# A diagonal recurrence spread over two engines, reordered gate products, shorter projection tiles

**Profile.** How to read it: one execution, slowest core, us unless ns; L and a number is a source line. 1 busy time by engine, 2 the same in 40 slices (tenths; PEclk the granted TensorE clock), 3 DMA queues, 4 the chain that set the end, 5 groups by cost and what they waited for, 6 DMA issues and landing times.

```text
span 818.3 us, 12775 instructions
## 1 busy us (share of the span) xinstructions
PE 778.5 (95%) x5231; PEld 700.7 (86%) x5231; DVE 497.5 (61%) x776; ACT 427.0 (52%) x588; POOL 247.0 (30%) x100
## 2 busy tenths in 40 slices
PE   7897899999999999999998989999999999999995
PEld 5796689999999999999986878888888888888974
DVE  6999634231122111128674754668899898898985
ACT  5662225344444444463743334356767588587673
POOL 5000024775875977479740000102020100000001
PEclk9999899999999999999998999999999999999998
DMA  9519036425535452474269202698999899889701
GB/s 369 159 52 67 9 103 259 161 103 199 193 124 206 159 202 104 174 245 147 103 233 335 123 28 95 206 313 306 390 361 385 289 387 351 326 302 367 278 1 55
DMA packets 41468, 169.18 MB, mean 207 GB/s; under 512 B 13005, under 2 KB 14312, under 8 KB 33856
## 3 DMA queue, kind: packets, MB, share of 16 engines
q1 hardware_dynamic: 33488, 160.72, 53.7%
q10 hardware_dynamic: 6000, 1.57, 3.0%
q0 software_dynamic: 1920, 6.05, 2.7%
HBM read 159.92 MB, written 8.40 MB: 206 GB/s over the span
## 4 chain that ended last, share of the span: by engine, by line
PE 56%; DVE 16%; POOL 12%; issue 11%; ACT 3%; DMA 1%; POOLq 0%; SPq 0%; DVEq 0%; ACTq 0%
POOL w_lo L613 12%; PE pair L1750 6%; PE pair L1752 6%; PE pair L1751 6%; PE pair L2233 6%; PE pair L2228 5%; PE pair L2229 5%; PE pair L1784 4%; DVE m_lo L1101 3%; PE pair L2284 3%; PE pair L2285 3%; PE pair L2288 3%; PE pair L2303 1%; ACT m_hi L930 1%; PE pair L2101 1%
## 5 line engine op out<-in xcount | busy, mean ns | idle before, releaser
L613 POOL TENSOR_TENSOR w_lo<-ring,w_hi 128x2048 fp32r<-128x2048 f32 (+1 forms) x72 | 217.6, 3043 | 104.9 <-ACT w_hi L791 104.9
L1101 DVE TENSOR_TENSOR m_lo<-ring,m_hi 128x1792 fp32r<-128x1792 f32 (+1 forms) x120 | 195.1, 1650 | 32.9 <-ACT m_hi L930 31.6
L930 ACT CAST m_hi<-ring 128x1792 fp32r<-128x1792 f32 (+1 forms) x120 | 165.7, 1398 | 67.5 <-PE pair L2233 55.2
L1750 PE MATMUL pair<-x_hi,w_hi 128*128 128x280 f32 x544 | 160.5, 295 | 0.7 <-POOL w_lo L613 0.5
L1751 PE MATMUL pair<-x_lo,w_hi 128*128 128x280 f32 x544 | 159.0, 292 | 0.0
L1752 PE MATMUL pair<-x_hi,w_lo 128*128 128x280 f32 x544 | 158.9, 292 | 0.0
L791 ACT CAST w_hi<-ring 128x2048 fp32r<-128x2048 f32 x45 | 85.8, 1906 | 64.0 <-PE pair L1752 64.0
L1750 PEld LDWEIGHTS pair<-x_hi,w_hi 128*128 128x128 f32 x544 | 102.9, 189 | 4.0 <-DVE work L1371 2.2
L1751 PEld LDWEIGHTS pair<-x_lo,w_hi 128*128 128x128 f32 x544 | 102.9, 189 | 0.1
L1752 PEld LDWEIGHTS pair<-x_hi,w_lo 128*128 128x128 f32 x544 | 102.7, 189 | 0.0
L2228 PE MATMUL pair<-m_hi,xg_hi 128*128 128x448 f32 x256 | 94.8, 370 | 0.9 <-ACT xg_lo L965 0.9
(11 more groups left out here) (389 smaller groups left out, 1255.9 us busy)
## 6 DMA issues: line engine op xcount, KB each, us to landing
ring<-in_main SPq DMA_DIRECT2D x58, 1024.0 KB, 4.9
ring<-in_up SPq DMA_DIRECT2D x64, 896.0 KB, 6.0
ring<-in_down SPq DMA_DIRECT2D x56, 512.0 KB, 5.6
work<-in_sgla SPq DMA_DIRECT2D x8, 512.0 KB, 4.3
out_glas<-work SPq DMA_DIRECT2D x8, 512.0 KB, 2.9
xT<-in_xT SPq DMA_DIRECT2D x1, 1120.0 KB, 5.2
token_rows<-xtok_hi POOLq DMA_DIRECT2D x1, 1056.0 KB, 9.0
token_rows<-xtok_lo POOLq DMA_DIRECT2D x1, 1056.0 KB, 12.4
```

The lines of the kernel that those rows point to most:

```text
L613: last = nc.gpsimd.tensor_tensor(w_lo[i % 3][:, t, :], ring[:, i % RAW, :].rearrange("p (t m) -> p t m", m=P)[:, t, :], w_hi[i % 3][:, t, ...
L930: nc.scalar.copy(m_hi[n % NHI][:, 0:size], ringf[:, at_:at_ + size]).then_inc(hi_ready, 1)
L1101: v.tensor_tensor(m_lo[:, at_:at_ + size], ringf[:, at_:at_ + size], m_hi[n % NHI][:, 0:size].bitcast(F32), ALU.subtract).then_inc(lo_read ...
L1750: mm(out, wh, hi, start=start, stop=False)
```

**Old kernel.**

| what | before |
| --- | --- |
| median of three executions | 821.0 us |
| the profiled execution | 820.05 us |
| its span | 818.3 us |
| PE busy | 778.5 us, 95% of the span |
| DVE (VectorE) busy | 497.5 us, 61% |
| ACT (ScalarE) busy | 427.0 us, 52% |
| POOL (GpSimd) busy | 247.0 us, 30% |
| shares of the chain that ended last | PE 56%, DVE 16%, POOL 12%, issue 11% |

**Computes.**

```python
def even_layer(...):
    xn = rmsnorm(h, norm_mix)
    u = xn @ w_in
    u_a, u_b = u[..., :D_POOL], u[..., D_POOL:]
    y_a = pool_mix(u_full, start_pos, n_past, w_pool, pool_scale)
    y_b, hr, hi = s5_mix(u_b, h0_re, h0_im, ...)     # h[t] = lambda * h[t-1] + B u[t]; y = C h + d u
    z = jax.nn.gelu(y_b)
    y_b = z * jax.nn.sigmoid(z @ w_glu + b_glu)
    h = h + jnp.concatenate([y_a, y_b], axis=-1) @ w_out
    h = h + swiglu(rmsnorm(h, norm_ffn), w1, w3, w2)
    return h, u_full[:, -POOL_BUF:], hr, hi

def odd_layer(...):
    proj = rmsnorm(h, norm_mix) @ w_in
    q, k, v, g = jnp.split(proj, ...)
    ...                                              # GLA, gate, w_out, then top-2 of 8 experts
```

**Patch.** Of the four blocks, three are turned back on GpSimd, the last on VectorE. `turned` has two buffers (the second over `sig`). The turned inputs of a block are written over their sources in PSUM, so a bank is free for the next projection when its scan has ended, not when its inputs are read. TensorE makes the first part of block 0's outputs ahead of the projection of block 3, and the first quarter of the gate products between the outputs of blocks 1 and 2; the pool products stand ahead of the last quarter, as before. The pooling states of prompt and samples are one contiguous tensor in and out, and ScalarE copies 16 more columns for each of four groups. A one-column sigmoid is put ahead of the pool products. The q and g tiles of the GLA projections leave out the first 16 columns, which two memsets set to zero. Two semaphores are merged.

```diff
@@ -158,8 +158,9 @@
         uS = region(ST, UW)
         toep = region(ST, P)
         hP = region(2, ST * (VW + 1)).rearrange("p x (j m) -> p x j m", j=ST)
-        turned = region(2, STEP * NSTEP).rearrange("p x (j m) -> p x j m", j=4)
+        turned = [region(2, 4 * NSTEP).rearrange("p x (j m) -> p x j m", j=4)]
         sig = region(2, T)
+        turned.append(sig.rearrange("p a b -> p (a b)")[:, 0:8 * NSTEP].rearrange("p (x j m) -> p x j m", x=2, j=4))
         cblk = region(2, ST, 32)
         bcmp = region(2, ST, 16)
         ccmp = region(2, ST, 16)
...
@@ -172,12 +173,15 @@
         cP = ringx[:, 4096:8192].rearrange("p (j x d c) -> p j x d c", j=ST, x=2, d=4)
         bP = ringx[:, 8192:12288].rearrange("p (j x d c) -> p j x d c", j=ST, x=2, d=4)
         scr0 = sq[:, :, :].rearrange("p a b -> p (a b)")
-        rotA, rotB, backC, backS = (
+        poolC, poolS, rotB, backC = (
             scr0[:, 8 * NSTEP * n:8 * NSTEP * (n + 1)].rearrange("p (x j m) -> p x j m", x=2, j=4) for n in range(4))
+        backS = rotB
         ycat = region(DC, T)
         upad = region(NG, 16 + NPROMPT)
         z = region(4, T)
-        pbuf = region(NG, NSAMP * 16).rearrange("p g (b t) -> p g b t", b=NSAMP)
+        pstate = region(NG, (NSAMP + 1) * 16)
+        prows = pstate.rearrange("p g (b t) -> p g b t", b=NSAMP + 1)
+        pbuf = prows[:, :, 0:NSAMP, :]
         h0 = region(2, ST, NSAMP)
         buS = region(2, ST, NSAMP)
         hS = region(2, ST, NSAMP)
...
@@ -447,6 +452,10 @@
 
             return (banks[0], banks[1], pairs[0][:, 1, :], pairs[1][:, 1, :])[o % 4] if o < 16 else banks[o % 2]
 
+        def first_column(o):
+
+            return 0 if 4 <= o < 16 else M0
+
...
@@ -499,7 +508,7 @@
             for n in range(2, W_OUT_E):
                 load_main(n, n, slot_full[n])
             sp.dma_start(wpool, wpool_d).then_inc(late_loaded, 16)
-            sp.dma_start(pbuf[:, :, :, 0:PAST], past_d).then_inc(late_loaded, 16)
+            sp.dma_start(pstate, past_d).then_inc(late_loaded, 16)
             for n in range(W_OUT_E, FFN_UP):
                 sp.wait_ge(*unit_end(n - W_OUT_E))
                 load_main(n, n - W_OUT_E, slot_full[n - W_OUT_E])
...
@@ -601,9 +610,21 @@
             nc.gpsimd.memset(toep, 0.0)
             nc.gpsimd.memset(upad[:, :, 0:16], 0.0)
             nc.gpsimd.memset(hP[:, :, :, NSAMP:NSAMP + 1], 0.0).then_inc(zeroed, 1)
-            pool.wait_ge(hs_ready, 1)
+
+            for b in range(3):
+                full = [P, 2, 4, NSTEP]
+                c, s = (bc(turnT[:, x, 4 * b:4 * b + 4].unsqueeze(1), full) for x in range(2))
+                h = hP[:, :, 4 * b:4 * b + 4, NSAMP + 1:]
+                pool.wait_ge(scanned, b + 1)
+                if b:
+                    pool.wait_ge(h_pool, b)
+                nc.gpsimd.tensor_tensor(poolC, turned[b % 2], c, ALU.mult)
+                nc.gpsimd.tensor_tensor(poolS, turned[b % 2], s, ALU.mult).then_inc(pool_link, 1)
+                pool.wait_ge(pool_link, b + 1)
+                nc.gpsimd.tensor_tensor(h[:, 0], poolC[:, 0], poolS[:, 1], ALU.subtract)
+                nc.gpsimd.tensor_tensor(h[:, 1], poolC[:, 1], poolS[:, 0], ALU.add).then_inc(h_pool, 1)
+            pool.wait_ge(hs_ready, 2)
             pool.dma_start(s5p_out, glast).then_inc(states_out, 16)
-            pool.wait_ge(hs_ready, 1)
             pool.dma_start(s5s_out, hS).then_inc(states_out, 16)
 
...
@@ -722,6 +743,7 @@
             def copy_pool(g):
                 act.wait_ge(dense_done, 2 * g + 2)
                 nc.scalar.copy(upad[:, g, 16:], banks[1][:, 0:NPROMPT])
+                nc.scalar.copy(prows[:, g, NSAMP, :], banks[1][:, NPROMPT - 16:NPROMPT])
                 nc.scalar.copy(pbuf[:, g, :, PAST], banks[1][:, NPROMPT:T]).then_inc(u_copied, 1)
 
...
@@ -766,10 +788,10 @@
             stack_steps(3)
             copy_pool(3)
             act.wait_ge(u_copied, 8)
-            act.dma_start(poolp_d, upad[:, :, 16 + NPROMPT - PAST:]).then_inc(pool_states, 16)
-            act.dma_start(pools_d, pbuf[:, :, :, 1:]).then_inc(pool_states, 16)
+            act.dma_start(pool_d, pstate).then_inc(pool_states, 16)
             for b in range(4):
                 outputs_gelu(b)
+            nc.scalar.activation(par[:, 19, 0:1], par[:, 0, 0:1], ACT.Sigmoid)
             for g in range(4):
                 act.wait_ge(dense_done, DENSE_POOL + g + 1)
                 nc.scalar.activation(ycat[:, g, :], banks[g % 2][:, 0:T], ACT.Copy,
...
@@ -1291,38 +1313,42 @@
                 full = [P, 2, 4, NSTEP]
                 vs = pairs[b % 2][:, :, 0:4 * VW].rearrange("p x (j m) -> p x j m", j=4)
                 c, s = (bc(turnT[:, x, 4 * b:4 * b + 4].unsqueeze(1), full) for x in range(2))
+                rot = pairs[b % 2][:, :, 0:4 * NSTEP]
                 dve.wait_ge(v_done, b + 1)
                 v.tensor_copy(buS[:, :, 4 * b:4 * b + 4, :], vs[:, :, :, NSTEP:VW])
-                v.tensor_tensor(rotA, vs[:, :, :, 0:NSTEP], c, ALU.mult)
-                v.tensor_tensor(rotB, vs[:, :, :, 0:NSTEP], s, ALU.mult).then_inc(v_used, 1)
-                dve.wait_ge(v_used, b + 1)
-                v.tensor_tensor(rotA[:, 0], rotA[:, 0], rotB[:, 1], ALU.add)
-                link(v.tensor_tensor(rotA[:, 1], rotA[:, 1], rotB[:, 0], ALU.subtract))
+                link(v.tensor_tensor(rotB, vs[:, :, :, 0:NSTEP], s, ALU.mult))
+                link(v.tensor_tensor(rot.rearrange("p x (j m) -> p x j m", j=4), vs[:, :, :, 0:NSTEP], c, ALU.mult))
+                v.tensor_tensor(rot[:, 0], rot[:, 0], rotB[:, 1].rearrange("p j m -> p (j m)"), ALU.add)
+                link(v.tensor_tensor(rot[:, 1], rot[:, 1], rotB[:, 0].rearrange("p j m -> p (j m)"), ALU.subtract))
 
             def scan(b):
                 m = magT[:, 4 * b:4 * b + 4].rearrange("p j m -> p (j m)")
+                if b >= 2:
+                    dve.wait_ge(h_pool, b - 1)
                 for x in range(2):
-                    last = v.tensor_tensor_scan(turned[:, x].rearrange("p j m -> p (j m)"), m,
-                                                rotA[:, x].rearrange("p j m -> p (j m)"), 0.0, ALU.mult, ALU.add)
-                link(last)
+                    last = v.tensor_tensor_scan(turned[b % 2][:, x].rearrange("p j m -> p (j m)"), m,
+                                                pairs[b % 2][:, x, 0:4 * NSTEP], 0.0, ALU.mult, ALU.add)
+                last.then_inc(scanned, 1)
 
             def turn_back(b):
                 full = [P, 2, 4, NSTEP]
                 c, s = (bc(turnT[:, x, 4 * b:4 * b + 4].unsqueeze(1), full) for x in range(2))
                 h = hP[:, :, 4 * b:4 * b + 4, NSAMP + 1:]
-                v.tensor_tensor(backC, turned, c, ALU.mult)
-                link(v.tensor_tensor(backS, turned, s, ALU.mult))
+                dve.wait_ge(scanned, b + 1)
+                v.tensor_tensor(backC, turned[b % 2], c, ALU.mult)
+                link(v.tensor_tensor(backS, turned[b % 2], s, ALU.mult))
                 v.tensor_tensor(h[:, 0], backC[:, 0], backS[:, 1], ALU.subtract)
-                v.tensor_tensor(h[:, 1], backC[:, 1], backS[:, 0], ALU.add).then_inc(h_ready, 1)
+                v.tensor_tensor(h[:, 1], backC[:, 1], backS[:, 0], ALU.add).then_inc(hs_ready, 1)
 
             skip_weights()
             for b in range(4):
                 turn_in(b)
                 scan(b)
-                turn_back(b)
-
+            turn_back(3)
+
+            dve.wait_ge(h_pool, 3)
             windows()
-            dve.wait_ge(h_ready, 4)
+            dve.wait_ge(hs_ready, 1)
             v.tensor_copy(glast.unsqueeze(3), hP[:, :, :, VW:VW + 1])
             shp = [P, ST, NSAMP]
             q = [scr[:, 128 * n:128 * n + 128].rearrange("p (a b) -> p a b", a=ST) for n in range(4)]
@@ -1335,7 +1361,7 @@
             link(v.tensor_tensor(q[2], q[2], q[3], ALU.add))
             v.tensor_tensor(hS[:, 0], q[0], buS[:, 0], ALU.add)
             v.tensor_tensor(hS[:, 1], q[2], buS[:, 1], ALU.add).then_inc(hs_ready, 1)
-            dve.wait_ge(pool_states, 2 * 16)
+            dve.wait_ge(pool_states, 16)
             for m in range(4):
                 dve.wait_ge(sig_ready, m + 1)
                 v.tensor_tensor(ycat[:, 4 + m, :], z[:, m, :], sig[:, m % 2, :], ALU.mult).then_inc(gated, 1)
@@ -1363,14 +1389,17 @@
 
             def take(o):
                 dve.wait_ge(dense_done, DENSE_IN_O + o + 1)
-                b = tile_bank(o)[:, 0:T]
+                c0 = first_column(o)
+                b = tile_bank(o)[:, c0:T]
                 if o < 4:
-                    ins = v.scalar_tensor_tensor(qT[:, o, :], b, float(P) ** -0.5, rstd[:, :], ALU.mult, ALU.mult)
+                    ins = v.scalar_tensor_tensor(qT[:, o, c0:], b, float(P) ** -0.5, rstd[:, c0:], ALU.mult, ALU.mult)
                 else:
-                    to = kT[:, o - 4, :] if o < 8 else vT[:, o - 8, :] if o < 16 else gS[:, o - 16, :]
-                    ins = v.tensor_tensor(to, b, rstd[:, :], ALU.mult)
```

(92 more changed lines are left out.)

**Forecast.** The prediction took VectorE to bound the recurrence, with everything behind waiting for this chain. It counted 4.5 us there and 1.5 us for shorter GLA tiles: 821.0 - 6.0 = 815.0 us, range 811.5 to 819.5.

**Effect.** The edit saved 1.3% of the run time.

The changed kernel takes 810.38 us (807.55 to 811.65, four executions) against 820.34 for the kernel before beside it, a ratio of 0.9873 [0.9845, 0.9901]. Timed again beside the last experiments it took 809.56 us, a ratio of 0.9850 [0.9823, 0.9877]. So it is 10 to 12 us faster. The forecast was 815.0 us, with a range from 811.5 to 819.5.

The account below looks back on a forecast made before the run.

Parts of the forecast that it names:

- the 4.5 us counted up to the start of the output projection: Recurrence to output projection: start near 92.5 us instead of 98.11, or 94 with slower gate matmuls; 4.5 us counted.
- VectorE bounds the recurrence, and the fourth scan ends near 76.2 us: Recurrence: VectorE's chain runs without a gap; three turn backs on GpSimd remove 6.75 us, extra costs give 76.2 us.
- the 0.2 us a block put down for an extra link and PSUM writes: Recurrence on VectorE: an extra link and writes to PSUM cost about 0.2 us in each block.
- GpSimd needs 3.6 us for a turn back and keeps pace: Recurrence: 1632 elements at 2.2 ns each take GpSimd about 3.6 us, within VectorE's 3.8 us a block.
- two blocks of outputs cost TensorE 6.2 us: TensorE behind the fourth scan: two blocks of outputs take 6.2 us, by 2.25 us for two of three parts.
- the case that the slower gate matmuls stay: TensorE before the output projection: if 24 gate matmuls still take 7.42 us, the projection starts at 94 us.
- the short tiles give 2 us, of which 1.5 are counted: GLA projections: sixteen columns less save about 7 ns in each of 288 matmuls, 2 us; 1.5 us counted.
- the contiguous states and the sigmoid lie off the chain: Pooling state transfers and the sigmoid: both lie off the chain; no gain in the sum.
- The way to slower: Recurrence: VectorE stands still beside GpSimd, 3.6 us for each of three blocks against 6.75 removed; 823 us, slower 0.05.

**Why the prediction was too small.**

The kernel is 10 to 12 us faster, and 6.0 had been forecast. Main cause, as forecast: three turn backs left VectorE's chain, which sets the end of the recurrence. With all four on VectorE and the rest of the change kept, the kernel took 817.4 us, a ratio of 0.9933 to the kernel before, against 0.9873 and 0.9850 for the whole change: 5 to 7 us of the gain. Two terms of the sum failed: the 4.5 us counted up to the start of the output projection, which measured 6.6 and 7.7 in two traces of the changed kernel, and the contiguous pooling states, put at nothing, which alone were worth 2.8 us in the kernel before.

- That VectorE bounds the recurrence, and the fourth scan ends near 76.2 us: right in the main, the number in part by luck. The scan ended at 77.96 and 76.83 us in two traces. VectorE stood 1.74 and 0.62 us for TensorE's projection of the second block, which the forecast left out; TensorE was the later the lower its clock had been at 16 to 24 us (0.61 and 0.79). Two other errors partly cancelled: a turn back holds VectorE for 2.1 us (64.74 to 66.84 us in the kernel before), not the 2.25 counted up to TensorE's start; and no row stood behind the 0.2 us a block put down for an extra link and PSUM writes. With all four turn backs on VectorE a block takes 5.95 us instead of 5.82, 0.13 more.
- That GpSimd needs 3.6 us for a turn back and keeps pace: the price was low, it needs 4.24 us and more, while VectorE's blocks follow every 3.7 us. The second buffer takes up the difference, and the third turn back ends 1.8 us behind the fourth scan, where gate products fill TensorE's wait.
- That two blocks of outputs cost TensorE 6.2 us, and 4.5 us are to be counted for the recurrence: mis-sized. The price was read from products that had run at the lower clock (2.25 us for two of three parts; the 0.85 us that 6.2 leaves for the remaining part stood in none of its rows). In the changed kernel the two blocks take 3.3 us (80.11 to 83.44). The 4.5 also lay near the case that the slower gate matmuls stay, which would start the output projection at 94 us; the clock stayed at 1.00, and it started at 91.53. So it starts 6.6 us earlier than before (7.7 in the second trace). Extra products in the waits of the kernel before held its clock at 1.00 and shortened the stretch behind the turn backs from 13.66 to 11.18 us; as they ran past the last turn back, that kernel as a whole was no faster (ratio 1.0018). So filling TensorE's waits pays again in the work behind them, if the filling ends in time. The Trainium skill, page "TensorE: Matmul & The Clock Gate", section "Part 1: The HAM clock gate", says that the slow clock is the default and that activity releases it; these two traces agree, 1.00 with the extra products and 0.50 without, at 82 to 86 us.
- That the short tiles give 2 us, of which 1.5 are counted: near, 1.7 us to the last tile. In the whole time they can't be told from nothing: with all 280 columns put back into the q and g tiles the kernel took 812.2 us, a ratio of 0.9880.
- That the contiguous states and the sigmoid lie off the chain: this step failed for the states. Alone, they made the kernel before 2.8 us faster, ratio 0.9966 [0.9950, 0.9982]. Their transfers lie off the chain of waits, and the recurrence ended no earlier; but TensorE's clock was higher behind it, and a dip at 359 us was gone. In place of the dip came a slower stretch at 16 to 24 us. Why the clock moved stays open. A chain of waits shows who waited for whom, not the clock at which the work on it ran. The sigmoid was not tried alone, but the traces leave it nothing to gain: from the output projection's start to ScalarE's step between the gate logits the kernel before takes 259.21 us, and the changed kernel with all columns, which has the early sigmoid, 259.20.
- The way to slower, that VectorE stands still while GpSimd works, did not come: VectorE's two scans of a block take 1.33 us beside GpSimd, as before. Only the last turn back, with both operands in SBUF, was held: its two products took 1.11 and 1.28 us instead of 0.72, and GpSimd's last operation 1.25 instead of 0.77. VectorE's product of the same shape with one input in PSUM took 0.71 us beside GpSimd. The Trainium skill, page "SBUF — State Buffer", section "SBUF: two separate sides", says that a VectorE operation with two SBUF inputs and a GpSimd operation that reads SBUF shut each other out; the trace agrees. That the inputs left in PSUM kept the loop free is read from these rows; the loop with both inputs in SBUF was not run beside GpSimd.

The parts, 5 to 7, 1.7 and 2.8 us, come to 9.5 to 11.5, beside 10 to 12 measured. They need not add up: the states were timed in the kernel before, the other two in the changed kernel, and each works on the same clock.

**What to carry to other kernels.**

Before a price is taken from a row, look at the granted clock of its stretch: the outputs behind a wait took 2.25 us here, and 1.26 once the wait was filled. When work goes to GpSimd beside VectorE, one operand of VectorE's operations in PSUM is worth keeping: here such a product took 0.71 us beside GpSimd, and one with both in SBUF up to 1.28. A transfer that nothing on the chain waits for is not yet free: change it alone and time it, and compare the clock by stretch.

**What the runs showed of the hardware.**

The pattern of the granted clock over the span differs between kernels, and parts that nothing waits for can go with a shift of it: in all six traces with the contiguous states a slower stretch at 16 to 24 us (0.59 to 0.80) stands in place of one at 358 to 364 us (0.71 in the kernel before). A slow stretch far ahead can set a later wait: the changed kernel's two traces had 0.61 and 0.79 at 16 to 24 us, and VectorE stood 1.74 and 0.62 us for TensorE at 65 to 67 us. The mean granted clock of an execution goes with its time: in 17 executions of the kernel before, the fastest (817.22 us) had 0.986 and the slowest (824.45 us) 0.976. So a difference of 1 to 2 us between two single traces can be the clock's; the gains told here in us were read from stretches on the chain or from ratios of many executions.
